# Moving the modulation weight sum of an adaLN decoder layer from VectorE to ScalarE and GpSimd

**Profile.** The page is one execution under the profiler, slowest core; times in us unless marked ns, Lnnn a source line. Parts: engine busy times, 40 slices in busy tenths (PEclk is TensorE's granted clock), DMA queues, the critical chain, the costliest instruction groups (busy, mean ns, idle before and its releaser), DMA issues.

```text
span 1648.3 us, 22559 instructions
## 1 busy us (share of the span) xinstructions
PE 1524.2 (92%) x6943; PEld 1211.3 (73%) x6944; DVE 1404.3 (85%) x1145; ACT 1029.4 (62%) x833; POOL 202.6 (12%) x137
## 2 busy tenths in 40 slices
PE   1899999468999999999999999999999999999992
PEld 1555577457888888888888888888888888888871
DVE  4498766648999899999999999999999999999987
ACT  1113744236777777777777777777777777777761
POOL 1001542101010000000010000000100000001014
PEclk9998979579999999999999999999999999999996
DMA  9924330755888884778888888889888883888864
GB/s 336 418 109 132 149 106 39 282 222 217 364 362 361 364 360 202 310 323 347 357 360 354 362 359 360 334 336 373 363 361 371 367 368 152 323 364 355 331 248 192
DMA packets 80050, 494.21 MB, mean 300 GB/s; under 512 B 13714, under 2 KB 14454, under 8 KB 26172
## 3 DMA queue, kind: packets, MB, share of 16 engines
q1 hardware_dynamic: 48908, 331.15, 49.1%
q10 hardware_dynamic: 19008, 138.42, 20.9%
q0 software_dynamic: 12112, 24.37, 4.2%
HBM read 489.15 MB, written 25.44 MB: 312 GB/s over the span
## 4 chain that ended last, share of the span: by engine, by line
PE 83%; DVE 9%; DMA 5%; issue 1%; ACT 1%; SPq 1%; DVEq 0%; ACTq 0%; POOLq 0%
PE ps L1531 30%; PE ps L1560 23%; PE ps L1534 15%; DMA w_slots<-in_w_mod 3%; DVE arena L857 2%; PE ps L1507 2%; PE ps L1514 2%; PE ps L1525 2%; PE ps L1284 2%; DMA arena<-h_scratch,cur_tok 2%; PE ps L1406 2%; PE ps L1497 2%; PE ps L1287 1%; PE ps L1550 1%; DVE arena L816 1%
## 5 line engine op out<-in xcount | busy, mean ns | idle before, releaser
L713 ACT ACTIVATE w_ring<-w_slots 128x2048 fp32r<-128x2048 f32 x272 | 521.6, 1919 | 259.1 <-PE ps L1534 168.6
L1095 DVE TENSOR_TENSOR w_ring<-w_slots,w_ring 128x2048 fp32r<-128x2048 f32 x272 | 616.5, 2287 | 75.3 <-ACT w_ring L713 71.1
L1531 PE MATMUL ps<-w_ring,xT 128*128 128x512 f32 x2176 | 554.2, 397 | 0.0
L1531 PEld LDWEIGHTS ps<-w_ring,xT 128*128 128x128 f32 x2176 | 405.0, 189 | 85.2 <-issue 0.3
L1560 PE MATMUL ps<-w_ring,aT 128*128 128x512 f32 x1632 | 383.5, 394 | 0.0
L1560 PEld LDWEIGHTS ps<-w_ring,aT 128*128 128x128 f32 x1632 | 307.0, 188 | 67.2 <-DVE w_ring L1101 0.4
L1101 DVE TENSOR_TENSOR w_ring<-w_slots,w_ring 128x2048 fp32r<-128x2048 f32 x136 | 308.2, 2287 | 25.5 <-ACT w_ring L717 25.5
L717 ACT ACTIVATE w_ring<-w_slots 128x2048 fp32r<-128x2048 f32 x136 | 261.1, 1922 | 62.8 <-PE ps L1534 53.7
L1534 PE MATMUL ps<-w_ring,xT 128*128 128x512 f32 x1088 | 292.0, 390 | 0.0
L1534 PEld LDWEIGHTS ps<-w_ring,xT 128*128 128x128 f32 x1088 | 204.2, 188 | 44.2 <-DVE w_ring L1095 0.5
L477 POOL DMA_INDIRECT ys_scratch<-arena,cur_out x33 | 63.5, 1925 | 901.8 <-ACT arena L708 901.8
(11 more groups left out here) (254 smaller groups left out, 1231.3 us busy)
## 6 DMA issues: line engine op xcount, KB each, us to landing
w_slots<-in_exp_w SPq DMA_DIRECT2D x260, 1024.0 KB, 10.0
w_slots<-in_exp_w ACTq DMA_DIRECT2D x132, 1024.0 KB, 7.1
w_slots<-in_w_mod SPq DMA_DIRECT2D x16, 1024.0 KB, 18.6
w_slots<-in_w_in SPq DMA_DIRECT2D x8, 1024.0 KB, 20.9
w_slots<-in_w_mod SPq DMA_DIRECT2D x16, 512.0 KB, 5.2
w_slots<-ys_scratch SPq DMA_DIRECT2D x4, 2048.0 KB, 11.5
w_slots<-in_w_out SPq DMA_DIRECT2D x4, 1024.0 KB, 4.8
arena<-in_x SPq DMA_DIRECT2D x1, 2048.0 KB, 14.6
```

Source lines behind the costliest of these rows:

```text
L713: nc.scalar.activation(w_ring[:, (k + off) % NRING, HI, :], w1_slots[:, k, :], ACT.Copy).then_inc(h_w1, 1)
L1095: V.tensor_tensor(w_ring[:, r, LO, :], w1_slots[:, k, :], w_ring[:, r, HI, :].bitcast(F32), ALU.subtract).then_inc(d_w1, 1)
L1531: T.matmul(ps[:, n, :], xT[:, x, k, :], w_ring[:, r, HI, 512 * n:512 * n + 512], start=False, stop=False)
```

**Timings so far.**

| what | value |
|---|---|
| time, median of 3 (lowest to highest) | 1648.86 us (1646.78 to 1650.13) |
| profiled execution: its time, its span | 1650.13 us, 1648.3 us |
| busy over the span: PE, DVE, ACT, POOL | 1524.2, 1404.3, 1029.4, 202.6 us |
| window 75 to 89 us: PE, DVE, ACT, POOL busy | 14.00, 13.28, 1.20, 0.00 of 14 us |
| window 89 to 130 us: PE, DVE, ACT, POOL busy | 40.51, 40.74, 5.20, 0.00 of 41 us |
| window 130 to 195 us: PE, DVE, ACT, POOL busy | 62.07, 46.64, 33.86, 26.26 of 65 us |
| granted PE clock in those three windows | 1.00, 0.97, 0.94 |

**Computes.**

```python
cond = jax.nn.silu(c)                      # (1, 1024)
mod = cond @ w_mod[l] + b_mod[l]           # w_mod: 1024 x 6144
shift1, scale1, gate1, shift2, scale2, gate2 = jnp.split(mod, 6, axis=-1)
h = _modulate(_rmsnorm(x, norm1_g[l]), shift1, scale1)      # x: 512 x 1024
proj = h @ w_in[l]                                          # 1024 x 2048
y_conv = conformer_conv(...)      # GLU, causal depthwise conv of 31 taps, norm, silu
y_attn = moba_attention(...)
y_pool = multiscale_pool(...)
y_sgu = spatial_gating(...)
mixed = _rmsnorm(concatenate([y_conv, y_attn, y_pool, y_sgu]))
x = x + gate1 * (mixed @ w_out[l])
h = _modulate(_rmsnorm(x, norm2_g[l]), shift2, scale2)
x = x + gate2 * moe_ffn(h, ...)            # top 4 of 32 experts
return _rmsnorm(x, final_norm_g)
```

**Modification.** The 16 chunks no longer pass through DVE. ACT multiplies each chunk by its scalar, in place in `w2_slots`. POOL (GpSimd) adds the scaled chunks: the second of each group of eight is added to the first into the accumulator, the further ones are added to the accumulator, which makes seven additions to a group. A buffer is loaded again when POOL has added its chunk. ACT scales chunks 0 to 3 before it takes the first product of the projection out of PSUM, and the others between the later ones, so that all 16 are scaled ahead of the attention loop. On POOL the additions stand ahead of the pooling branch.

```diff
             for i in range(2 * KC):
                 if i >= 4:
-                    sp.wait_ge(s["v_modB"], i - 3)
+                    sp.wait_ge(s["g_added"], i - 3)
...
             for c in range(4):
-                sp.wait_ge(s["v_modB"], 2 * KC - 3 + c)
+                sp.wait_ge(s["g_added"], 2 * KC - 3 + c)
...
+            for i in range(2 * KC):
+                pool.wait_ge(s["a_scaled"], i + 1)
+                acc = acc1 if i < KC else acc2
+                if i % KC == 0:
+                    continue
+                if i % KC == 1:
+                    nc.gpsimd.tensor_tensor(acc, w2_slots[:, (i - 1) % 4, :], w2_slots[:, i % 4, :], ALU.add).then_inc(s["g_added"], 2)
+                else:
+                    pool.wait_ge(s["g_added"], i)
+                    nc.gpsimd.tensor_tensor(acc, acc, w2_slots[:, i % 4, :], ALU.add).then_inc(s["g_added"], 1)
...
-            for i in range(BASE):
+            def scale_chunk(c):
+                act.wait_ge(l_w2[c % 4], 16 * (c // 4 + 1) if c < KC else 32 * (c // 4))
+                nc.scalar.activation(w2_slots[:, c % 4, :], w2_slots[:, c % 4, :], ACT.Copy,
+                                     scale=cond[:, c % KC:c % KC + 1]).then_inc(s["a_scaled"], 1)
+
+            for c in range(4):
+                scale_chunk(c)
+            scaled = 4
+            for i, until in enumerate((4, 4, 4, 5, 7, 8, 10, 12, 12, 13, 14, 16)):
                 evac(i)
+                for c in range(scaled, until):
+                    scale_chunk(c)
+                scaled = until
...
-            def mod_chunk(c):
-
-                acc, w = (acc1 if c < KC else acc2), w2_slots[:, c % 4, :]
-                dve.wait_ge(l_w2[c % 4], 16 * (c // 4 + 1) if c < KC else 32 * (c // 4))
-                if c % KC == 0:
-                    V.tensor_scalar(acc, w, cond[:, 0:1], None, ALU.mult).then_inc(s["v_modB"], 1)
-                else:
-                    dve.wait_ge(s["v_modB"], c)
-                    V.scalar_tensor_tensor(acc, w, cond[:, c % KC:c % KC + 1], acc, ALU.mult, ALU.add).then_inc(s["v_modB"], 1)
-
-            for c in range(KC):
-                mod_chunk(c)
...
             for i in range(NA + 2):
                 if i < NA:
                     att_scores(i)
-                if i < KC:
-                    mod_chunk(KC + i)
...
-            pe.wait_ge(s["v_modB"], KC)
+            pe.wait_ge(s["g_added"], KC)
             column_sums(0, acc1, s["m_modA"])
...
-            pe.wait_ge(s["v_modB"], 2 * KC)
+            pe.wait_ge(s["g_added"], 2 * KC)
```

More of the change, by code:

```diff
@@ L244, in build @@
         names = """e_act e_glu m_modA t_par c_par c_cond a_ss v_var a_sd v_xn t_bias c_bias v_mod0 m_mod0 c_mod t_hT a_hT
-                   p_proj v_modB m_mod c_mod12 t_wmix c_wmix g_pw v_conv t_conv
+                   p_proj a_scaled g_added m_mod c_mod12 t_wmix c_wmix g_pw v_conv t_conv
                    v_convE g_poolT g_chain m_pool v_cen v_sgu m_sgu v_sguE s_att v_att a_att t_att a_attT o_att v_attO
```

**After the run.** The kernel now needs 2.9% more time.

The changed kernel takes 1697.72 us (median; 1695.39 to 1700.03), the kernel before beside it 1649.49 us. The ratio is 1.0294, with a 95% interval of 1.0277 to 1.0311: 48 us slower. The profiled execution has a span of 1696.3 us against 1648.3.

The account below looks back on a forecast made before the run. PE was taken to bound the gain, before the transposes and in the attention loop: 1648.9 - 0.5 - 1 = 1647.4 us, hardly measurable. The stated prediction was 1647.2 us, between 1642 and 1652.

Parts of the forecast that it names:

- GLU and convolution start 3 to 4 us earlier: Before the attention loop: with 14 operations of 2.35 us off DVE, the GLU starts some 3 to 4 us earlier.
- PE bounds the gain there to 0.5 us: At the transposes behind the convolution: PE's column sums end at 129.06 us, so the transposes move forward by only 0.5 us.
- POOL ends near 141 to 145 us, ACT near 133 to 137 us: New work: POOL's additions end near 141 to 145 us; ACT reaches the attention loop near 133 to 137, about 4 us slack.
- The attention loop gives 1 us: Attention loop: DVE loses 18 us of work, but PE's idle 2.9 us bounds the gain, of which 1 us is taken.
- The rival: POOL's additions stretched beside DVE's convolution, late chunks, first softmax held up some 5 us: 1653 us; slower given 0.15.

**Why the prediction was wrong.**

The prediction was 1647.2 us (its terms add up to 1647.4), no measurable change. The kernel takes 1697.7 us, 48 us more.

**The main cause.** The multiply-adds of DVE's convolution have two SBUF operands each, and so have POOL's additions. Run side by side they take turns: a DVE operation that meets an addition waits until the whole addition is over, and takes 5.0 us where its record alone is 0.74 us long. While POOL added, from the start of the convolution at 84.8 to 143.4 us, DVE got in 13 operations that alone need 13 x 0.66 = 8.6 us. The loss is 58.6 - 8.6 = 50 us; the earlier start gives back 3.9, which leaves 46; the traces show 46.9 us at the transposes behind the convolution, and the whole kernel is 48.2 us slower. Keeping the convolution's accumulators in PSUM, with every other part of the change in place, brings the kernel back to 1653.4 us beside 1651.2 before. Putting seven such additions into the kernel before, and nothing else of the change, costs 23.2 us.

**GLU and convolution start 3 to 4 us earlier: right.** The convolution started at 84.8 and not at 88.7 us.

**PE bounds the gain there to 0.5 us: right as a bound, and of no use.** PE's column sums, which stand ahead of the transposes, ended at 129.3 us (129.1 forecast). The step took for granted that the convolution would still end near 125 us, at 0.66 us an operation. This is the step that failed: the duration of DVE's operations was carried over from a trace in which POOL stood still all through the convolution (0.00 us busy in the windows from 75 to 130 us), and what POOL's additions would do to it was put at nothing without a reason. The convolution took 91.5 us, from 84.8 to 176.3, where it had taken 40.8.

**POOL ends near 141 to 145 us, ACT near 133 to 137 us: right for POOL, a little late for ACT.** POOL ended at 143.3 us, ACT's last scaling at 130.7 us, and no evacuation or softmax was held up by it.

**The attention loop gives 1 us: not there.** From the first scores to the DVE operation that follows the last projection product it lasted 59.7 us before (134.45 to 194.17), and 59.7 us (140.62 to 200.36) with the accumulators in PSUM and the eight chunks off DVE, at a granted clock of 0.97 in both. The 2.9 us of idle time of PE between 130 and 195 us, from which the term was taken, lie ahead of the loop, between the transposes and the first scores: inside the loop PE was busy 59.72 of 59.72 us before. PE sets the pace, and the 17.6 us of which DVE was relieved there (43.22 to 25.62 us busy) were worth nothing.

**The rival: right pair of engines, wrong direction.** As the strongest way to a slower kernel I named POOL's additions being stretched beside the convolution, which would bring late chunks and 5 us. POOL was stretched by 0.16 us an addition; the stretched engine was DVE, by 4.3 us an operation that met one, and it is on the chain.

**What the trace of before already had.** Both directions of the exclusion were in it. Its timeline, DVE and POOL in the second half of the attention loop:

```profile
204.39 0.69 DVE L909 TENSOR_TENSOR arena<-arena,lrows 128x512 f32<-128x512 f32 x1
205.07 4.52 POOL L449 TENSOR_TENSOR wo_lo<-w_slots,wo_hi 128x2048 fp32r<-128x2048 f32 x1 [1.27 <-ACT wo_hi L628]
205.11 5.04 DVE L910 TENSOR_TENSOR arena<-arena,lrows 128x512 f32<-128x512 f32 x1
```

Two equal DVE operations, one right behind the other. The second has its start 0.04 us after that of an addition on POOL and ends 0.56 us after it: it waited for the whole addition. And where DVE had the long operations (the chunks of 2.35 us), POOL paid. The timeline of POOL before, and then the same operation after, with DVE free of chunks:

```profile
160.51 2.26 POOL L423 COPY arena<-arena 64x2 f32<-64x2 f32 x1
```
```profile
202.80 0.19 POOL L434 COPY arena<-arena 64x2 f32<-64x2 f32 x1
```

Two elements a partition took 2.26 us: the copy starts 0.13 us after a chunk on DVE (160.38 us, 2.34 us long) and ends 0.05 us after it. That the chunks keep their 2.35 us beside POOL looks like independence. They keep it because they are the long turns.

The Trainium skill says this in the page "SBUF — State Buffer". By its section "Who interferes with whom", a DVE instruction with two SBUF inputs contends with a GpSimd instruction that reads SBUF, and one with at most one SBUF input outside the two-port modes doesn't; by its section "SBUF: two separate sides", the one that comes second waits for the whole instruction of the other. The traces agree, with 5.0 us for the two-operand form and 0.747 us for the form with its accumulator in PSUM. The first of these sections counts `tensor_scalar`, as an operation that can enter a two-port mode, among those that can contend; here it took 4.58 us into SBUF and 0.81 us into PSUM, both beside POOL's additions.

**What stays open.** I didn't run a form of the change in which no DVE operation at all meets an addition. The kernel with the accumulators in PSUM still has two small ones on its chain (3.68 and 3.48 us). What the change would be worth without them wasn't measured; the unchanged pace of PE in the attention loop speaks for next to nothing. Nor does any run show why the turns overlap a little.

**What to carry to other kernels.**

GpSimd that shows as idle is no free room while VectorE runs operations with two SBUF operands: count nearly all of GpSimd's time as lost to VectorE (50 of 58.6 us here). Cutting GpSimd's additions in four changed only who waits how long (1694.5 us instead of 1697.7). Before work is moved there, look in the trace for a short operation of one engine that took about as long as the operation of the other that it met; one such row gives the price of one meeting. If the work must run side by side, give VectorE one of its operands in PSUM (for `tensor_scalar`, the result), and look for tiny SBUF operations on the chain behind it as well.

**What the runs showed of the hardware.**

- A VectorE multiply-add of 128 x 512 f32 with two SBUF operands took 0.74 us alone (one every 0.66 us), 1.75 us beside GpSimd additions of 128 x 512 (1.26 us alone, 1.71 us here) and 5.0 us beside those of 128 x 2048 (4.53 us alone, 4.8 us here). While neither engine waited for anything else, the turns alternated one for one.
- An operation of 8 elements a partition took 3.68 us in such a place, where it took 0.17 us before. It ended with the addition that it met, so its time went by what was left of the addition and not by its own size.
- With the second operand in PSUM the same multiply-add took 0.747 us beside GpSimd's additions, against 0.739 us with both in SBUF and GpSimd idle: moving the accumulator cost next to nothing.
- PE's granted clock was 0.50 (1.2 GHz) from 129.3 to 184.0 us in the changed kernel, where PE stood idle for 47 us, and 1.00 (2.4 GHz) from 187.8 us to the end of the loop. In the kernel before it was 0.50 from 129.0 to 137.0 us, around 2.9 us of idle time, and 1.00 from 140.3 us. So the long wait didn't bring a slow attention loop behind it: 60.4 us (181.29 to 241.67) against 59.7 before.
